# The sum of two weight blocks moved from VectorE into an accumulating transfer, and four pieces in place of three

## The edit

W11 is loaded as before into slot a. In each mixed unit after the first pair, GpSimd waits until W12 has landed in slot b and then issues a second transfer of W11 from memory onto slot b, which adds as it writes; its semaphore tells ScalarE and VectorE that T1 is there. VectorE's own addition for T1 is gone. The pieces T1 to T4 are rounded and subtracted one by one in the order T1, T2, T3, T4 (before: T1, T3, then T4 and T2 as one double piece). TensorE's last three products of a unit, the banks given to the transposes, and the counts that free raw slots follow the new order.

```diff
-        U_BANKS = (B_P7, B_P4, B_P6, B_22)
+        U_BANKS = (B_P6, B_P7, B_P4, B_22)
...
+        t1_summed = [sem(f"t1_summed{half}") for half in range(2)]
...
+        def t1_count(layer, p, u):
+
+            if u == 3:
+                return p * 16 + (7 * layer * 16)
+            return p * 32 + (7 * layer * 32 - 32 + 16 * u)
...
-                in_unit(layer, p, 2, 0, at + 6, at + 8)
+                in_unit(layer, p, 2, 0, at + 7, at + 8)
...
-                    free = (at - 10, at - 2, at + 2, at + 6)[g]
+                    free = (at - 9, at - 1, at + 2, at + 6)[g]
                     load_unit(g % 2, [out_view[layer][:, bass.ds(p * 8 + 2 * i, 2), SW * g:SW * (g + 1)] for i in range(4)],
-                              free, free + 2)
+                              free, (at - 8, at, at + 4, at + 8)[g])
...
+            def t1_sums(layer, p):
+
+                for u in (1, 2, 3):
+                    half, kt = u // 3, 8 * (u // 2) + 2 * (u % 2)
+                    pool.wait_ge(raw_landed[RAW * half + 1], i_landed(layer, p, (0, 0, 2, 3)[u]) * 16)
+                    pool.dma_start(raw_half[half][:, 1], in_rows[layer][:, kt:kt + 2, bass.ds(p * (2 * SW), SW)],
+                                   accum_op=ALU.add).then_inc(t1_summed[half], 16)
...
-                        hi_sum(at + 4, spot, half, 1, sums + 1)
-                        hi_sum(at + 5, spot + 1, half, 0, sums + 3)
+                        hi_sum(at + 4, spot, half, 1, t1_summed[half], t1_done)
+                        hi_sum(at + 5, spot + 1, half, 3, w_summed, sums + 1)
                     else:
-                        hi_sums(at + 6, spot, half, 1, sums + 4)
+                        hi_sum(at + 6, spot, half, 0, w_summed, sums + 2)
+                        hi_sum(at + 7, spot + 1, half, 2, w_summed, sums + 3)
...
-            def t1_sum(half, landed):
-
-                a, b = raw_half[half][:, 0], raw_half[half][:, 1]
-                dve.wait_ge(raw_landed[RAW * half], landed * 16)
-                dve.wait_ge(raw_landed[RAW * half + 1], landed * 16)
-                nc.vector.tensor_tensor(b, a, b, ALU.add).then_inc(w_summed, 1)
...
+                    elif step == 2:
+                        lo_sum(at + 4, tail, half, 1)
+                        dve.wait_ge(t1_summed[half], t1_done)
                         dve.wait_ge(lo_ready, at + 4)
                         nc.vector.tensor_tensor(d, d, b, ALU.add).then_inc(w_summed, 1)
-                        dve.wait_ge(w_summed, sums + 2)
+                        dve.wait_ge(w_summed, sums + 1)
                         nc.vector.tensor_tensor(a, d, a, ALU.subtract).then_inc(w_summed, 1)
+                        lo_sum(at + 5, tail + 1, half, 3)
                         nc.vector.tensor_tensor(c, c, d, ALU.add).then_inc(w_summed, 1)
-                        lo_sum(at + 5, spot + 1, half, 0)
+                    elif step == 3:
+                        lo_sum(at + 6, tail + 2, half, 0)
                     else:
-                        lo_pair(at + 2 * lot, spot, half, lot % 2)
+                        lo_sum(at + 7, tail + 3, half, 2)
...
-                t1_sum(0, i_landed(layer, p, 0))
-                mix_lo_lots(at, slot, 0, sums, (0,))
+                mix_lo_lots(at, slot, 0, sums, t1_count(layer, p, 1), (0,))
                 if not second:
                     out_add(layer, p - 2, 2)
-                mix_lo_lots(at, slot, 0, sums, (1, 2))
+                mix_lo_lots(at, slot, 0, sums, t1_count(layer, p, 1), (1, 2))
                 if not second:
                     out_add(layer, p - 2, 3)
-                mix_lo_lots(at, slot, 0, sums, (3,))
+                mix_lo_lots(at, slot, 0, sums, t1_count(layer, p, 1), (3, 4))
...
-                mixed(B_P7, MIX_S3, u, (slot + 5) % HALVES, begin, end).then_inc(pe_done, 1)
-                pe.wait_ge(lo_ready, at + 8)
+                mixed(B_P6, MIX_S2, u, (slot + 5) % HALVES, begin, end).then_inc(pe_done, 1)
                 if begin:
                     pe.wait_ge(u_taken, done - 2)
-                mixed(B_P4, MIX_22, u, (slot + 6) % HALVES, begin, end).then_inc(pe_done, 1)
+                pe.wait_ge(lo_ready, at + 7)
+                mixed(B_P7, MIX_S3, u, (slot + 6) % HALVES, begin, end).then_inc(pe_done, 1)
                 if begin:
                     pe.wait_ge(u_taken, done - 1)
-                mixed(B_P6, MIX_S2, u, (slot + 7) % HALVES, begin, end).then_inc(pe_done, 1)
+                pe.wait_ge(lo_ready, at + 8)
+                mixed(B_P4, MIX_22, u, (slot + 7) % HALVES, begin, end).then_inc(pe_done, 1)
```

More of the change, by code:

```diff
@@ L485, in inv_rms, with mlp @@
                 nc.gpsimd.tensor_tensor(rms[:, k, :], mean[:, k, :], neg_half[:, 0:TB], ALU.pow).then_inc(rms_done, 1)
-            for k in range(3):
-                inv_rms(k)
+            in_rows = w_mlp_in.rearrange("l (c p) n -> l p c n", p=P)
+            def t1_sums(layer, p):
[4 more added lines that the diff above has]
+                                   accum_op=ALU.add).then_inc(t1_summed[half], 16)
+            def mlp(layer):
+                t1_sums(layer, 1)
+                with nc.gpsimd.Fori(1, 3) as it:
+                    for c in range(2):
+                        t1_sums(layer, it * 2 + c)
+                for p in (6, 7):
+                    t1_sums(layer, p)
+            inv_rms(0)
+            inv_rms(1)
+            mlp(0)
+            inv_rms(2)
             for t in range(PAIRS):
@@ L492, in _ @@
             inv_rms(3)
+            mlp(1)
             for tb in range(TB):
@@ L512, in hi_pair, with hi_sum, mix_hi_lots @@
                 nc.scalar.activation(w_hi[:, slot:slot + 2], raw_half[half][:, 2 * cd:2 * cd + 2], ACT.Copy).then_inc(hi_ready, 2)
-            def hi_sum(at, slot, half, i, summed):
-                act.wait_ge(w_summed, summed)
+            def hi_sum(at, slot, half, i, done, count):
+                act.wait_ge(done, count)
                 act.wait_ge(pe_done, at - 7)
                 nc.scalar.activation(w_hi[:, slot], raw_half[half][:, i], ACT.Copy).then_inc(hi_ready, 1)
[L520 to L526, removed]
+            def mix_hi_lots(at, slot, half, landed, sums, t1_done, lots):
                 for lot in lots:
@@ L635, in in_pair @@
                 at, slot = i_at(layer, p), (4 * par + LATER * layer) % HALVES
-                sums = p * 12 + (84 * layer - 12)
+                sums = p * 9 + (63 * layer - 9)
                 if isinstance(p, int) and p == 1:
-                    mix_hi_lots(at, slot, 0, i_landed(layer, p, 0), sums, (0, 1, 2))
+                    mix_hi_lots(at, slot, 0, i_landed(layer, p, 0), sums, t1_count(layer, p, 1), (0, 1, 2))
                     act.wait_ge(rms_done, 2 * layer + 2)
@@ L641, in in_pair @@
                         square_relu(layer, 0, i)
-                    mix_hi_lots(at, slot, 0, i_landed(layer, p, 0), sums, (3,))
+                    mix_hi_lots(at, slot, 0, i_landed(layer, p, 0), sums, t1_count(layer, p, 1), (3,))
                 else:
-                    mix_hi_lots(at, slot, 0, i_landed(layer, p, 0), sums, range(4))
+                    mix_hi_lots(at, slot, 0, i_landed(layer, p, 0), sums, t1_count(layer, p, 1), range(4))
                 round_u(layer, p - 1, False)
@@ L647, in in_pair @@
                     hi_pair(at + 8 + 2 * cd, slot + 2 * cd, 1, cd, i_landed(layer, p, 1))
-                mix_hi_lots(at + 12, (slot + 4) % HALVES, 0, i_landed(layer, p, 2), sums + 4, range(4))
-                mix_hi_lots(at + 20, (slot + 4) % HALVES, 1, i_landed(layer, p, 3), sums + 8, range(4))
+                mix_hi_lots(at + 12, (slot + 4) % HALVES, 0, i_landed(layer, p, 2), sums + 3, t1_count(layer, p, 2), range(4))
+                mix_hi_lots(at + 20, (slot + 4) % HALVES, 1, i_landed(layer, p, 3), sums + 6, t1_count(layer, p, 3), range(4))
             def out_pair(layer, p, par):
@@ L863, in lo_sum, with mix_lo_lots @@
                 nc.vector.tensor_tensor(w_lo[:, slot], raw_half[half][:, i], w_hi[:, slot].bitcast(F32), ALU.subtract).then_inc(lo_ready, 1)
-            def t1_sum(half, landed):
-                a, b = raw_half[half][:, 0], raw_half[half][:, 1]
-                dve.wait_ge(raw_landed[RAW * half], landed * 16)
-                dve.wait_ge(raw_landed[RAW * half + 1], landed * 16)
-                nc.vector.tensor_tensor(b, a, b, ALU.add).then_inc(w_summed, 1)
-            def mix_lo_lots(at, slot, half, sums, lots):
+            def mix_lo_lots(at, slot, half, sums, t1_done, steps):
@@ L874, in mix_lo_lots @@
                 a, b, c, d = (raw_half[half][:, i] for i in range(4))
-                for lot in lots:
-                    spot = (slot + 2 * lot) % HALVES
-                    if lot == 0:
+                tail = (slot + 4) % HALVES
+                for step in steps:
+                    if step == 0:
                         dve.wait_ge(hi_ready, at + 2)
[L879 to L882, removed]
```

(8 more changed lines are left out.)

## What the kernel has to compute

```python
D_MODEL = 2048; SEQ = 256; D_FF = 4 * D_MODEL

def sqrelu_mlp(h, w_in, w_out):          # h: 256 x 2048, w_in: 2048 x 8192, w_out: 8192 x 2048
    u = jax.nn.relu(h @ w_in)
    return (u * u) @ w_out

for l in range(DEPTH):                   # DEPTH = 2
    ...
    h = h + sqrelu_mlp(rms_norm(h, mlp_norm[l]), w_mlp_in[l], w_mlp_out[l])
```

## Where the time went without the edit

| | |
|---|---|
| time, median of 3 runs | 1846.7 us (1846.04 to 1846.81) |
| time of the profiled execution | 1846.67 us |
| its span | 1844.9 us |
| TensorE (PE) busy | 1799.5 us, 98% |
| VectorE (DVE) busy | 1426.3 us, 77% |
| ScalarE (ACT) busy | 977.3 us, 53% |
| GpSimd (POOL) busy | 9.2 us |
| chain that ended last | PE 82%, DVE 9%, ACT 5%, issue 3%, DMA 1% |
| read from memory | 345.55 MB |
| SyncE's DMA queue, share of the 16 DMA engines | 56.7% |
| granted TensorE clock | 0.999 |

### Its profile

How to read it: one execution, slowest core, us unless ns; L and a number is a source line. 1 busy time by engine, 2 the same in 40 slices (tenths; PEclk the granted TensorE clock), 3 DMA queues, 4 the chain that set the end, 5 groups by cost and what they waited for, 6 DMA issues and landing times.

```text
span 1844.9 us, 22951 instructions
## 1 busy us (share of the span) xinstructions
PE 1799.5 (98%) x8173; PEld 1487.5 (81%) x8173; DVE 1426.3 (77%) x1380; ACT 977.3 (53%) x1021; POOL 9.2 (0%) x15
## 2 busy tenths in 40 slices
PE   6999999999999999999999999999999999999998
PEld 5778787878787878888888888878787878788786
DVE  6787879788888886755557776788888879787876
ACT  6664655564646454643345545654646455554643
POOL 0000000000000000000000000000000000000000
PEclk9999999999999999999999999999999999999999
DMA  9446656565657474566664446365647474646671
GB/s 317 145 159 206 197 193 218 177 206 193 203 165 240 151 243 151 177 194 190 189 195 146 137 156 223 124 223 184 208 164 243 150 237 136 227 161 206 198 256 69
DMA packets 178487, 348.78 MB, mean 189 GB/s; under 512 B 10642, under 2 KB 10852, under 8 KB 178020
## 3 DMA queue, kind: packets, MB, share of 16 engines
q1 hardware_dynamic: 177696, 345.88, 56.7%
q10 hardware_dynamic: 708, 1.81, 0.3%
HBM read 345.55 MB, written 2.10 MB: 188 GB/s over the span
## 4 chain that ended last, share of the span: by engine, by line
PE 82%; DVE 9%; ACT 5%; issue 3%; DMA 1%; POOL 0%; DVEq 0%; SPq 0%; ACTq 0%; POOLq 0%
PE bank L1356 21%; PE bank L1358 20%; PE bank L1357 20%; PE bank L1332 6%; PE bank L1330 6%; PE bank L1331 6%; DVE w_lo L857 3%; ACT w_hi L512 2%; ACT w_hi L524 2%; PE bank L1377 1%; DVE arena L884 1%; PE bank L1348 1%; DVE w_lo L845 1%; DVE arena L886 1%; DVE arena L887 1%
## 5 line engine op out<-in xcount | busy, mean ns | idle before, releaser
L857 DVE TENSOR_TENSOR w_lo<-raw,w_hi 128x2048 fp32r<-128x2048 f32 x128 | 293.0, 2289 | 107.1 <-ACT w_hi L512 68.0
L1356 PE MATMUL bank<-w_hi,u_hi_a 128*128 128x512 f32 x896 | 350.3, 391 | 0.0
L1358 PE MATMUL bank<-w_hi,u_lo_a 128*128 128x512 f32 x896 | 348.8, 389 | 0.0
L1357 PE MATMUL bank<-w_lo,u_hi_a 128*128 128x512 f32 x896 | 348.7, 389 | 0.0
L857 DVE TENSOR_TENSOR w_lo<-arena,w_hi 128x2048 fp32r<-128x2048 f32 x128 | 291.6, 2287 | 54.6 <-ACT w_hi L512 42.5
L1356 PE MATMUL bank<-w_hi,mix_hi 128*128 128x512 f32 x684 | 269.4, 394 | 20.1 <-DVE w_lo L857 18.5
L512 ACT ACTIVATE w_hi<-arena 128x2048 fp32r<-128x2048 f32 x114 | 217.5, 1918 | 103.9 <-PE bank L1358 100.5
L512 ACT ACTIVATE w_hi<-raw 128x2048 fp32r<-128x2048 f32 x100 | 188.2, 1909 | 157.7 <-PE bank L1358 148.7
L1357 PE MATMUL bank<-w_lo,mix_hi 128*128 128x512 f32 x684 | 266.4, 389 | 0.0
L1358 PE MATMUL bank<-w_hi,mix_lo 128*128 128x512 f32 x684 | 266.3, 389 | 0.0
L505 ACT ACTIVATE w_hi<-raw 128x1024 fp32r<-128x1024 f32 x128 | 133.6, 1062 | 150.6 <-PE bank L1332 143.6
(11 more groups left out here) (173 smaller groups left out, 2598.3 us busy)
## 6 DMA issues: line engine op xcount, KB each, us to landing
raw<-in_w_mlp_in SPq DMA_DIRECT2D x128, 512.0 KB, 4.5
arena<-in_w_mlp_in SPq DMA_DIRECT2D x128, 512.0 KB, 5.3
raw<-in_w_mlp_out SPq DMA_DIRECT2D x128, 512.0 KB, 5.0
arena<-in_w_mlp_out SPq DMA_DIRECT2D x128, 512.0 KB, 4.9
raw<-in_w_kv SPq DMA_DIRECT2D x64, 512.0 KB, 4.5
raw<-in_w_q SPq DMA_DIRECT2D x32, 512.0 KB, 4.6
raw<-in_w_o SPq DMA_DIRECT2D x32, 512.0 KB, 4.0
raw<-in_pool_w SPq DMA_DIRECT2D x8, 512.0 KB, 7.5
```

Source lines behind the costliest of these rows:

```text
L857: nc.vector.tensor_tensor(w_lo[:, slot:slot + 2], raw_half[half][:, 2 * cd:2 * cd + 2], w_hi[:, slot:slot + 2].bitcast(F32), ALU.subtract) ...
L1356: nc.tensor.matmul(bank[:], hi, w_hi[:, slot, kk, :], start=begin, stop=False)
L1357: nc.tensor.matmul(bank[:], hi, w_lo[:, slot, kk, :], start=False, stop=False)
L1358: return nc.tensor.matmul(bank[:], lo, w_hi[:, slot, kk, :], start=False, stop=end)
```

## Forecast, written ahead of the run

TensorE, busy 98% of the span, was taken to bound the kernel. About 15 of its 18.5 us of low-half waits would go, with added costs off the path: 1831 us predicted, range 1824 to 1858 us.

## Measured

Slower: a run takes 1.4% more time than it did.

The kernel with the change took 1871.6 us (median, 1870.8 to 1873.7) against 1846.6 us before: ratio 1.0137, 95% interval 1.0120 to 1.0155, slower by 25.0 us. The profiled execution's span went from 1844.9 to 1872.0 us. TensorE's busy time rose from 1799.5 to 1811.5 us, by 12.0 us, though its 8173 instructions are the same, and the rest of the span from 45.4 to 60.5 us, by 15.1 us; the two make the 27.1 us of span.

The account below looks back on a forecast made before the run.

Parts of the forecast that it names:

- TensorE bounds the kernel, and its wait for a low half in the third mixed unit is what can be won: Mixed units, 14 column pairs: TensorE's low-half waits total 18.5 us, ending last in the third; about 15 us should go.
- Two of the three saved additions lie ahead of the stall, 2.4 us a pair: VectorE, mixed units: two 1.2 us additions removed before TensorE's 1.3 us stall in each pair, enough to remove most of it.
- The reload of unit 2 starts near 446, W12 is there near 451: Unit 2, first slots: reload waits for T3's low half, starting near 446 instead of 443.00; W12 lands 4.5 us later.
- The accumulation has about 6.5 us, and a few microseconds more are absorbed: Unit 2: adding transfer has 6.5 us before T1 is wanted at 457.38; T1's low half is 9 us early.
- The rival that was named: GpSimd's issue plus adding transfer take 12 us, not 6; time about 1861 us; chance of slower overall 0.23.

## Afterwards

### Why the prediction was wrong

**The main cause.** The change made the kernel slower by 25.0 us (1846.6 to 1871.6). Half is the order of the four single pieces: with T1 still made by VectorE and only the pieces and their order changed, the kernel took 1859.7 us, 13.1 more than before. The other half is T1 landing late in unit 2: with only that unit's T1 given back to VectorE the changed kernel took 1860.7 us, 10.8 less, and the 1 us that it still lies above the kernel with the four pieces and no transfer is within the noise. The transfer alone, with the old pieces, took 1847.2 us, which is the time before; it is late only behind the reload that the new order delays. In both halves the loss comes out at the same place: TensorE waits for VectorE's sum of the first hidden block (`c_11` in the program) before the second product, 25.0 us with the four pieces and 30.0 us in the changed kernel, where before it had no such wait, and behind some of these waits its clock falls to half for a few microseconds.

**"TensorE bounds the kernel, and its wait for a low half in the third mixed unit is what can be won": the first is right, the second was wrong.** The wait did go, from 20.1 to 3.9 us, and with the four pieces alone to 0.2 us. But the next wait stood right behind it. Before, in the pair looked at, TensorE's last matmul of the third mixed unit started at 485.77 and the second product at 486.06, just after VectorE's `c_11` ended at 485.93. Pieces that are ready 2 us earlier inside the unit bring TensorE to that barrier earlier and no further. The barrier is a chain in the order of ScalarE's and VectorE's programs: T4 rounded, P1 (one of the two banks that `c_11` adds) copied, the first piece of the second product rounded, its low half, `c_11`. When the copy was put ahead of T4's rounding and `c_11` ahead of the low half, nothing else changed, the kernel with the four pieces fell from 1859.7 to 1835.0 us and the wait there from 25.0 to 9.7 us. That is 11.5 us under the kernel before, so the wait that the prediction named can be won, but only with this barrier moved too. This is the step that failed most: the sum took the longest wait of the page for the whole of what stood in the way.

**"Two of the three saved additions lie ahead of the stall, 2.4 us a pair": wrong.** They lie ahead of it in time, but between them and it ScalarE waits for TensorE to give up a slot of the high halves. With the transfer alone VectorE worked 46 us less and TensorE's wait stayed at 18.4 us (before 18.5 us); in the third mixed unit the stretch from the rounding that waits for TensorE to T3's rounding was 7.96 us against 7.95 us.

**"The reload of unit 2 starts near 446, W12 is there near 451": right.** In the same pair, laid on the old time scale, the reload starts at 445.97 and GpSimd issues at 451.88.

**"The accumulation has about 6.5 us, and a few microseconds more are absorbed": the time was too small, and the rest was absorbed only in part.** The transfer took 9.6 us from issue to landing there, a median of 9.8 us for the 28 transfers into that half, so the low half of T1 came 3.7 us late. In the pair looked at TensorE did not wait for T1 itself, as was forecast. But VectorE works in one fixed order: 0.9 us of the delay was left at unit 3, because VectorE has slack between, and 1.2 us at `c_11`, of which the new order alone makes 0.3 us. There it met the barrier, and giving this one addition back to VectorE was worth 10.8 us. The forecast time came from a plain load's 4.5 us. Without the addition the same transfer landed in 7.0 us and the kernel took 1861.8 us in one run. Into the other half it landed in 6.3 us with the addition and 4.1 us without. GpSimd's issue itself takes 1.20 us. The four loads of unit 3, issued from 460.43 on, stand beside the transfer; that they make the landing longer was not tried by itself. The Trainium skill, DMA: Bandwidth & Descriptors, in the section Anatomy of one DMA, fits its time as 2.0 us plus the bytes over 436 GB/s, an estimate of 3.2 us for 512 KB. The shortest median here, plain and into the other half, is 4.1 us, and the measurement decides.

**Left out of the sum: the clock.** TensorE was busy 12.0 us longer for the same matmuls. Behind the 2.3 us wait in the pair looked at, matmuls start 0.43 us apart instead of 0.23, and the granted clock of those 4 us is 0.61, with 0.50, the lower of its two levels, from 496 to 499. The Trainium skill, TensorE: Matmul & The Clock Gate, in the section What's actually happening, names 1.2 and 2.4 GHz as the two levels of this clock, set by how busy the engine has been; the trace's 0.50 and 1.00 agree. The fall came behind 7 of the 14 waits of the changed kernel and 5 of the 14 with the four pieces alone, and in the latter a wait of 1.80 us was followed by it in one pair and not in another. The kernel before waits as often in the third mixed unit, but for at most 1.37 us, and behind these waits the clock never fell. Over the span the granted clock was 0.993 against 0.999, about 0.006 x 1872 = 11 us. With the four pieces alone, where nothing lands late, a pair with a fall took 1.6 us longer than one without, 8.0 us for five, which is more than the waiting added; in the changed kernel the late T1 weighs more, for its pairs without a fall already took 88.1 us on average, against 86.6 us before. With the wait cut to 0.7 us a pair the clock stayed full in every pair. What decides between two waits of one length stays open.

**The rival that was named** was a slow transfer: 12 us for it, about 1 us a pair more lost than won, and 1861 us in all, which lay above the stated range's own upper end of 1858 us. The transfer took 9.6 us and was one half of the loss, 10.8 us or 0.8 us a pair, so this rival was near in its price. The other half, the barrier behind the wait, was not among the ways considered, and with it the time came out 10.6 us above the rival's.

### What to carry to other kernels

Before a wait of the bounding engine is counted as gain, look for what it waits for next: take the time at which its next releaser was ready and see how far behind it stood, here 0.1 us (the sum was ready at 485.93, TensorE began at 486.06). Work saved on another engine was worth nothing here, because that engine's chain waits for the bounding engine between the saved work and the stall: 46 us less on VectorE, 1847.2 against 1846.6 us. A transfer that replaces an addition needs its own landing time measured beside the loads it runs with, and the slot it lands in freed early enough.

### What the runs showed of the hardware that was not expected

- A 512 KB transfer that adds as it writes took 3.03 us of all 16 DMA engines in the changed kernel and 3.1 to 3.3 us in the other runs, the same transfer without adding 1.55 us, and SyncE's plain loads the same: 0.545 x 1872.0 us for 345.88 MB is 1.55 us per 512 KB (524288 bytes). Median landing was 9.8 and 7.0 us into one half of the slots, 6.3 and 4.1 us into the other. GpSimd's issue took 1.20 us with the addition and 0.72 us without.
- In a TensorE that is 97% busy over the span, single waits of 1.8 to 2.4 us were followed by 4 us at a mean granted clock of 0.57 to 0.66 in 12 of 18 cases (5 of 8 waits of 1.8 to 1.9 us with the four pieces alone, 7 of 10 of 2.2 to 2.4 us in the changed kernel). The 10 waits of 1.71 us in these two kernels, the 14 of 1.28 to 1.37 us in the kernel before and the 14 of 0.6 to 0.7 us with the barrier moved were followed by 1.00 each time. These are counts from one profiled execution of each kernel.
